# Channel sums of a layer norm added up on VectorE ahead of two statistics matmuls, in a streaming encoder

### What does this kernel compute?

```python
def layer(x, conv_hist, ...):
    u, v, ga, bv, bg, gb = split(x @ w_in)              # 1024 -> 6 x 512
    v = layer_norm(gelu(v), a_ln_g, a_ln_b)
    y_a = gelu(u) * spatial_gating(v) * silu(ga)        # 128-position chunks, 8 head groups
    a = bv * sigmoid(bg)
    c = depthwise_causal_conv(conv_hist, a, width=31) + b_conv_b
    y_b = silu(layer_norm(c, b_ln_g, b_ln_b)) * silu(gb)   # norm over the 512 channels
    y = concat(y_a, y_b) @ w_out
    return layer_norm(ALPHA * x + y, post_ln_g, post_ln_b)
```

### Which lines change?

ScalarE no longer writes the bf16 copy, and writes the squares as f32. VectorE adds the four channel blocks of `cT` and those of the squares in f32, six additions of 128x512 a unit; the last two write bf16. Each of the two statistics groups becomes a single matmul of that sum. The additions stand in VectorE's program before the last of the four layer norms of the unit before (`dve_norm`), and each pair waits for the block that it adds. `csq` becomes four f32 rows, which later also serve as the scratch `tmpd`; `csum` lies in its second row, and the running sum of `cT` in `rstd_b`.

```diff
@@ -216,6 +216,7 @@
         s_vf = sem("vf")
         s_vfd = sem("vfd")
         s_rs = sem("rs")
+        s_cadd = sem("cadd")
         s_cn = sem("cn")
         s_cs = sem("cs")
         s_um = sem("um")
@@ -238,8 +239,7 @@
         Sb = sb("Sb", [128, 16, 540], BF16)
         sgb = sb("sgb", [128, 4, TT])
         cT = sb("cT", [128, 4, TT])
-        cbf = sb("cbf", [128, 4, TT], BF16)
-        csq = sb("csq", [128, 4, TT], BF16)
+        csq = sb("csq", [128, 4, TT])
         mean_sb = sb("mean_sb", [128, TT])
         rstd_b = sb("rstd_b", [128, TT])
         nt_a = sb("nt_a", [128, TT])
@@ -271,8 +271,8 @@
         avb_f = [yT[:, 2 * l:2 * l + 2, :].rearrange("p k t -> p (k t)").bitcast(F32) for l in range(DEPTH)]
         vbb = [yT[:, 4 + l, :] for l in range(DEPTH)]
         junk = nt_a[:].bitcast(BF16).rearrange("p (b t) -> p b t", t=TT)
-        half = lambda t, h: t[:, 2 * h:2 * h + 2, :].rearrange("p m t -> p (m t)").bitcast(F32)
-        tmpd = [half(cbf, 0), half(cbf, 1), half(csq, 0), half(csq, 1)]
+        tmpd = [csq[:, m, :] for m in range(4)]
+        csum = csq[:, 1, :].bitcast(BF16).rearrange("p (b t) -> p b t", t=TT)
         ostage, avg_s, avb_s = tTt[0:NS, 0, :], tTt[0:NS, 1, :], tTt[0:NS, 2, :]
         vnx = vn[:, 1:3, :].rearrange("p b t -> p (b t)").bitcast(F32)
 
@@ -364,13 +364,11 @@
                 ins.then_inc(s_grp, 1)
 
         def pe_stats(e, un):
-            for kind, src in [("mean", cbf), ("sq", csq)]:
+            for b, kind in enumerate(["mean", "sq"]):
                 key = (un.n, kind, 0)
                 pe_free(e, key)
-                e.wait_ge(s_ev["A"], pb.empty((un.n, "conv", 3)))
-                for m in range(4):
-                    ins = e.matmul(bank(key)[:, 0:un.T], lhsT=onesb[:], rhs=src[:, m, 0:un.T], start=(m == 0), stop=(m == 3))
-                ins.then_inc(s_grp, 1)
+                e.wait_ge(s_cadd, 6 * un.n + 5 + b)
+                e.matmul(bank(key)[:, 0:un.T], lhsT=onesb[:], rhs=csum[:, b, 0:un.T], start=True, stop=True).then_inc(s_grp, 1)
 
         def pe_bias(e):
             for l in range(DEPTH):
@@ -509,8 +507,7 @@
                 key = (n, "conv", m)
                 e.wait_ge(s_grp, pb.full(key))
                 e.activation(out=cT[:, m, 0:T], in_=bank(key)[:, 0:T], func=AF.Identity, bias=cbc(l, m), scale=1.0)
-                e.activation(out=csq[:, m, 0:T], in_=bank(key)[:, 0:T], func=AF.Square, bias=cbc(l, m), scale=1.0)
-                e.activation(out=cbf[:, m, 0:T], in_=bank(key)[:, 0:T], func=AF.Identity, bias=cbc(l, m),
+                e.activation(out=csq[:, m, 0:T], in_=bank(key)[:, 0:T], func=AF.Square, bias=cbc(l, m),
                              scale=1.0).then_inc(s_ev["A"], 1)
 
         def act_mean(e, un):
@@ -652,7 +649,7 @@
             e.scalar_tensor_tensor(out=xr[:PT, :], in0=xr[:PT, :], scalar=prs[:PT, j:j + 1], in1=pbb[:PT, :],
                                    op0=ALU.mult, op1=ALU.add).then_inc(s_xo, 1)
 
-        def dve_out(e, un):
+        def dve_out(e, un, nxt=None):
             n, PT = un.n, un.pt
             for j in range(un.nj):
                 for n2 in range(2):
@@ -667,6 +664,8 @@
                     e.wait_ge(s_pg, 16 * 2 * (un.layer + 1))
                 if j:
                     dve_norm(e, un, j - 1)
+            if nxt is not None:
+                dve_csum(e, nxt)
             dve_norm(e, un, un.nj - 1)
 
         def dve_nav(e, un):
@@ -695,6 +694,24 @@
                         ins = e.scalar_tensor_tensor(out=alast[:, m, s, :], in0=b_tanh(un, m)[:, c0 + w - 32:c0 + w], scalar=1.0,
                                                      in1=bank(key)[:, c0 + w - 32:c0 + w], op0=ALU.add, op1=ALU.mult)
                 ins.then_inc(s_ev["D"], 1)
+
+        def dve_csum(e, un):
+            n, T = un.n, un.T
+            c = lambda m: cT[:, m, 0:T]
+            q = lambda m: csq[:, m, 0:T]
+            acc = rstd_b[:, 0:T]
+            a0 = 6 * n
+            e.wait_ge(s_ev["A"], pb.empty((n, "conv", 1)))
+            e.tensor_tensor(out=acc, in0=c(0), in1=c(1), op=ALU.add).then_inc(s_cadd, 1)
+            e.tensor_tensor(out=q(0), in0=q(0), in1=q(1), op=ALU.add).then_inc(s_cadd, 1)
+            e.wait_ge(s_ev["A"], pb.empty((n, "conv", 2)))
+            e.wait_ge(s_cadd, a0 + 2)
+            e.tensor_tensor(out=acc, in0=acc, in1=c(2), op=ALU.add).then_inc(s_cadd, 1)
+            e.tensor_tensor(out=q(0), in0=q(0), in1=q(2), op=ALU.add).then_inc(s_cadd, 1)
+            e.wait_ge(s_ev["A"], pb.empty((n, "conv", 3)))
+            e.wait_ge(s_cadd, a0 + 4)
+            e.tensor_tensor(out=csum[:, 0, 0:T], in0=acc, in1=c(3), op=ALU.add).then_inc(s_cadd, 1)
+            e.tensor_tensor(out=csum[:, 1, 0:T], in0=q(0), in1=q(3), op=ALU.add).then_inc(s_cadd, 1)
 
         def dve_rstd(e, un):
             n, T = un.n, un.T
@@ -768,7 +785,7 @@
                     dve_yb(e, units[n - 1])
                     dve_vbn(e, un)
                     dve_vshift(e, un)
-                    dve_out(e, units[n - 1])
+                    dve_out(e, units[n - 1], un)
                     dve_sgu(e, un)
                     dve_rstd(e, un)
                     dve_cnorm(e, un)
@@ -784,6 +801,7 @@
                     dve_vbn(e, un)
                     dve_vshift(e, un)
                     dve_bias_operands(e)
+                    dve_csum(e, un)
                     dve_bias(e)
                     dve_rstd(e, un)
                 dve_cnorm(e, un)
```

### What does the profiler show before the change?

One profiled execution on the slowest core, in us unless ns is written; L12 is line 12 of the kernel. 1 busy time (PEld: TensorE's weight loads), 2 busy tenths in 40 slices (PEclk: granted clock), 3 DMA queues, 4 the chain that ended last, 5 costly groups with the idle time before them and its releaser, 6 DMA issues.

```text
span 2241.1 us, 42669 instructions; the slowest of 8 cores (2231.6 to 2241.1 us)
## 1 busy us (share of the span) xinstructions
PE 2137.8 (95%) x14256; PEld 984.5 (44%) x14256; DVE 1392.7 (62%) x2167; ACT 1092.6 (49%) x2007; POOL 874.7 (39%) x1271
## 2 busy tenths in 40 slices
PE   6599999999889999999999999999988999999995
PEld 2244444444434444444444444444444444444442
DVE  2366666676556666667576667656674666676666
ACT  2354545555445454555444455544454544555443
POOL 1234433443423444344344334424440443343344
PEclk9799999999999999999999999999999999999997
DMA  9866455445636655646997443434236444434431
GB/s 160 162 153 146 107 132 134 124 125 138 116 88 153 146 113 126 134 123 144 191 181 172 116 119 106 130 115 134 72 110 120 109 110 116 116 107 134 116 87 68
DMA packets 209447, 283.09 MB, mean 126 GB/s; under 512 B 94224, under 2 KB 162192, under 8 KB 205392
## 3 DMA queue, kind: packets, MB, share of 16 engines
q1 hardware_dynamic: 191920, 229.24, 38.6%
q0 software_dynamic: 17312, 51.12, 14.2%
HBM read 140.20 MB, written 85.54 MB: 101 GB/s over the span
## 4 chain that ended last, share of the span: by engine, by line
PE 90%; SPq 3%; DMA 3%; DVE 2%; issue 1%; POOL 1%; ACT 1%; POOLq 0%; DVEq 0%; ACTq 0%
PE pb L329 47%; PE pb L422 19%; PE pb L362 10%; PE pb L341 10%; SPq L973 3%; PE pb L372 3%; PE pb L406 1%; DMA Sb<-a2T 1%; DMA w_gb<-wb 1%; DVE xres L649 0%; POOL psc L834 0%; POOL yT L874 0%; DVE xres L663 0%; DVE yT L643 0%; DVE csq L753 0%
## 5 line engine op out<-in xcount | busy, mean ns | idle before, releaser
L422 PE MATMUL pb<-w_o,yT 128*128 128x512 bf16 x2080 | 461.6, 383 | 12.6 <-POOL yT L874 10.2
L663 DVE SCALAR_TENSOR_TENSOR xres<-xres,pb 128x512 f32<-128x512 f32 (+1 forms) x260 | 173.1, 684 | 352.3 <-PE pb L422 352.3
L478 ACT ACTIVATE nt_a<-xres 128x512 bf16<-128x512 f32 (+1 forms) x260 | 162.6, 626 | 365.4 <-DVE xres L663 365.4
L422 PEld LDWEIGHTS pb<-w_o,yT 128*128 128x128 bf16 x2080 | 205.2, 99 | 262.9 <-issue 23.2
L832 POOL TENSOR_TENSOR psc<-pst 128x2 f32<-128x2 f32 x130 | 85.7, 659 | 565.8 <-ACT nt_a L478 565.6
L867 POOL TENSOR_TENSOR tT<-tT,tmpa 128x512 f32<-128x512 f32 x128 | 171.3, 1364 | 336.0 <-ACT tmpa L562 336.0
L362 PE MATMUL pb<-Sb,Wst 128*32 128x512 bf16 (+1 forms) x4352 | 236.1, 376 | 37.9 <-DMA Sb<-a2T 37.9
L329 PE MATMUL pb<-xT,w_bg 128*128 128x512 bf16 (+1 forms) x1088 | 234.9, 375 | 17.4 <-DMA w_bg<-wb 17.4
L499 ACT ACTIVATE sgb<-pb 128x512 f32<-128x512 f32 x128 | 76.4, 597 | 358.8 <-PE pb L329 358.8
L649 DVE SCALAR_TENSOR_TENSOR xres<-xres,psc,pg 128x1024 f32<-128x1024 f32 x130 | 167.4, 1288 | 121.2 <-POOL prs L845 119.3
L329 PE MATMUL pb<-xT,w_bv 128*128 128x512 bf16 (+1 forms) x1088 | 230.9, 370 | 8.1 <-DVE cbf L753 7.2
(11 more groups left out here) (102 smaller groups left out, 2680.1 us busy)
## 6 DMA issues: line engine op xcount, KB each, us to landing
Sb<-a2T SPq DMA_DIRECT2D x512, 135.0 KB, 3.4
xres<-xp SPq DMA_DIRECT2D x64, 512.0 KB, 8.5
x1f<-xres SPq DMA_DIRECT2D x64, 512.0 KB, 3.0
xres<-x1f SPq DMA_DIRECT2D x64, 512.0 KB, 7.2
yp<-xres SPq DMA_DIRECT2D x64, 512.0 KB, 2.9
x1b<-xres POOLq DMA_DIRECT2D x64, 256.0 KB, 4.5
xT<-xpT POOLq DMA_DIRECT2D x15, 1024.0 KB, 8.8
w_o<-wb POOLq DMA_DIRECT2D x4, 1024.0 KB, 20.3
```

The source lines that it names most:

```text
L422: ins = e.matmul(bank(key)[:un.pt, :], lhsT=yT[:, k, 128 * j:128 * j + un.pt], rhs=W["o0" if n2 == 0 else "o1"][:, k, :], start=(k == 0), ...
L478: e.activation(out=junk[:PT, n2, :], in_=xres[j][:PT, 512 * n2:512 * n2 + 512], func=AF.Square, accum_out=pst[:PT, j, 1, n2:n2 + 1]).then_ ...
L663: e.scalar_tensor_tensor(out=xres[j][:PT, 512 * n2:512 * n2 + 512], in0=xres[j][:PT, 512 * n2:512 * n2 + 512], scalar=ALPHA, in1=bank(key) ...
```

### What were the times without the change?

| | before |
|---|---|
| time, median of 3 runs | 2243.24 us (2242.21 to 2508.07) |
| profiled execution, its time | 2242.62 us |
| its span, slowest core | 2241.1 us (cores: 2231.6 to 2241.1) |
| granted TensorE clock, slowest core | 0.980 of full speed |
| TensorE matmul busy | 2137.8 us (95%) |
| VectorE busy | 1392.7 us (62%) |
| ScalarE busy | 1092.6 us (49%) |
| GpSimd busy | 874.7 us (39%) |
| TensorE's part in the chain that ended last | 90% |
| busy time of the two statistics groups | 33.6 + 33.6 us |

### What did the forecast say?

The prediction took TensorE, busy for 95% of the span, to bound the kernel where the change acts. Its sum was 2243 - 41.5 (full units) + 4 (sample units) = 2206 us, with a range of 2196 to 2223.

### Faster or slower?

Run time went down by 1.3%.

The changed kernel took 2212.61 us at the median, the kernel before 2243.01 us on the same chip: ratio 0.9865, 95% interval [0.9848, 0.9883], a gain of 30.4 us or 1.35%. The time lies in the range that was given, 6.6 us above the likeliest value.

What follows compares the result with a forecast made beforehand.

Steps and rivals of the forecast that it cites:

- The rival that the prediction put first: Additions and later layer norm make TensorE wait about 2 us at gating or next output projection every unit; about 2265 us.
- Six matmuls less, 1.30 us a unit: TensorE statistics: two of eight matmuls stay, saving six eighths of 1.73 us in 32 full units, 41.5 us in all.
- The additions hide in an ordinary unit: VectorE: six additions, 4.1 us a unit, sums ready near 1033, before TensorE asks at 1036.2 less what it gained.
- Four microseconds for the sample units: Two sample units: statistics already wait, chained additions come behind a layer norm; about 2 us lost each, 4 us in all.
- The layer norm two or three microseconds later: VectorE: the last layer norm comes two or three microseconds later, mostly into time in which VectorE waited.
- The last unit: Final full unit, with the output projection behind it: counted among the 32 full units, each losing 1.30 us.

### Why was the prediction right in its mechanism, and 6.6 us low?

**Main cause.** The kernel gained 30.4 us because TensorE, which sets the pace, runs two statistics matmuls in a unit where it ran eight. A full unit went from 65.23 to 63.93 us, and the 25 ordinary units, those away from the two ends, the sample units and the change of layer, together lost 32.5 us. With the additions kept and eight matmuls put back, full units took 65.23 us again; with two matmuls and no additions at all, and ScalarE's copy still there, 63.93 us. The change of work on VectorE (117.9 us more) and on ScalarE (75.5 us less) did nothing for an ordinary unit. The rival that the prediction put first, a wait of about 2 us at the gating or the next output projection in every unit and an end at 2265 us, did not come: an ordinary unit is shorter by exactly the six matmuls.

**Six matmuls less, 1.30 us a unit: right.** The forecast took six eighths of the 1.73 us that eight statistics matmuls took, and the trace shows 1.30. The Trainium skill, page "TensorE: Matmul & The Clock Gate", section "Back-to-back issue gap", gives N/2.4 + 2.5 ns as the spacing of an isolated matmul at the upper clock, 215.8 ns for 512 columns, and an estimate from it is 1.3 us for six; the trace agrees, with 32 matmuls of the `v` block from 1341.68 to 1348.60, 216 ns each. For a sustained stream the same section of the Trainium skill gives about 131 ns, which isn't borne out here: these 32 follow each other without a gap.

**The additions hide in an ordinary unit: right.** They were expected to be ready 3.7 us after the start of the `v` block (near 1033 on the old timeline); measured, the last one ended 3.6 us after it and 3.3 us before the matmuls that read it. VectorE's waits ahead of the layer norm (121.2 to 55.1 us), the `v` statistics (94.5 to 11.5) and the gating (32.3 to 0.1) took up the additions and the later norm; at the gating none of it is left.

**Four microseconds for the sample units: the total came out, the reason only in part.** The two sample units and the full unit behind each together took 1.7 us more, where the matmuls would have saved 2.6 in the two full ones, so 4.3 us were lost. What the forecast had in mind is there, but smaller than the 2 us a sample unit that it took: TensorE asks for the statistics at once and waited 4.3 us for the chain of additions, where it had waited 3.1 us for ScalarE, so 1.2 us more in each and 2.4 in both:

```profile
1652.76 1.28 DVE L649 SCALAR_TENSOR_TENSOR xres<-xres,prs,pbb 128x1024 f32<-128x1024 f32 x1
...
1655.02 0.22 DVE L714 TENSOR_TENSOR csq<-csq 128x64 bf16<-128x64 f32 x1
...
1655.25 0.51 PE L371 MATMUL pb<-csq,onesb 128*128 128x64 bf16 x2 [4.28 <-DVE csq L714]
```

These lines are the changed kernel's timeline in the second sample unit: the sums stand behind a layer norm that ends at 1654.04, and the matmuls behind the last sum. The other 1.9 us are not explained. With the additions beside eight matmuls the wait was 4.3 us too, yet the four units took 1.6 us less than before; with two matmuls and no additions they took only 1.2 us less, and with the old statistics put back in the sample units 0.1 us more, so that 2.7 us were missing without an addition in them. One pair of these units differs by up to 6 us between the cores of a run. That the total came so near to 4 us is partly luck.

**The layer norm two or three microseconds later, "mostly into time in which VectorE waited": right in an ordinary unit, and this step failed at the layer change.** The last layer norm of an ordinary unit, before and after:

```profile
1031.65 1.28 DVE L652 SCALAR_TENSOR_TENSOR xres<-xres,prs,pbb 128x1024 f32<-128x1024 f32 x1
...
1346.59 1.28 DVE L649 SCALAR_TENSOR_TENSOR xres<-xres,prs,pbb 128x1024 f32<-128x1024 f32 x1
```

It ended 3.65 us after the start of the `v` block before and 6.19 us after it now, 2.5 us later. In the last unit of layer one it came 5.1 us later on core 1: there it had been done 0.85 us before the `v` block started, and behind the additions it has to wait for the last convolution block as everywhere. And the forecast looked at VectorE and not at what else waits for that norm. In this unit GpSimd's queue holds the bf16 store of the normed rows and behind it the weight loads of layer two, so the load of `w_gb` came 4.0 to 8.1 us late over the eight cores. The transfer engines are busy without a break there (share 0.97 to 1.01 on core 1), the shuffled convolution input came late, TensorE waited 2.5 to 5.6 us for it, and the convolution behind the wait took 8.5 to 9.6 us where 7.1 is usual. This unit and the next took 138.2 us, where 134.8 before and 1.30 us less in each would have made 132.2: 6.0 us lost. With the layer norm put ahead of the additions in that unit alone, they took 133.2 us, so 5.0 of the 6.0 us are the order of the norm and the additions. It seems to take the faster pace as well: with two matmuls and no additions, so at the full pace but with the norm on time, the two units took 132.5 us, and with the late norm at the old pace 135.8, 1.0 us more than before, which the scatter of the cores doesn't resolve. Which of the transfers behind the late norm holds up the convolution input was not tested.

**The last unit: missed, 2.3 us.** It was counted as one more unit at 1.30 us less, and took 92.2 us where it took 91.2. No next unit's input blocks stand between its gating and its output projection, so TensorE waits there for GpSimd, 10.2 us before and 11.8 us after. With two matmuls and no additions it still took 91.3 us: less time on TensorE becomes more wait, 11.2 to 11.6 us there. So the 1.3 us were not gained. The other 1.0 us come with the additions, since putting them beside eight matmuls also gave 92.2 us; why they lengthen this unit was not taken apart further.

The sum: 32 full units at 1.30 us are 41.6 us; less 6.0 at the layer change, 2.3 in the last unit and 4.3 around the sample units, that leaves 29.0 us, where the cores gained 29.1 on average (2236.0 to 2206.9). The terms are all measured on the same units, so this says that nothing else is missing, not that each cause is shown. The forecast had the first and the last of these terms, and nothing for the other two.

### What carries over to other kernels?

In the units where TensorE ran without gaps, the saving on it was worth the spacing of the matmuls taken away, and the work moved to another engine was free because its result was ready before it was asked for; read that distance (3.3 us here) in the timeline. Then check the units at the edges separately: the first, the last, the odd-shaped ones and the change of weights. An instruction that may be late on its own engine can still head a queue of transfers elsewhere, and one reordered unit there was worth 5 us of a 30 us change.

### What did the runs show of the hardware that was not expected?

The wait of TensorE at the layer change cost more than its length. Windows of the changed kernel on core 1 around the layer change (us, busy by engine, granted clock, share of the transfer engines, GB/s):

```profile
1121.60:1135.60 14.00, 13.98 (x65) 6.17 (x63) 7.85 (x15) 4.82 (x13) 5.55 (x13) 1.00 1.01 210
1135.60:1140.40 4.80, 0.00 (x0) 0.03 (x1) 3.92 (x7) 1.33 (x4) 3.56 (x7) 0.81 0.97 254
1140.40:1149.90 9.50, 9.49 (x129) 4.34 (x130) 2.57 (x4) 3.80 (x6) 4.13 (x8) 0.74 0.75 197
1149.90:1156.80 6.90, 6.90 (x36) 3.13 (x33) 5.91 (x9) 4.23 (x6) 0.88 (x3) 1.00 0.09 34
```

TensorE ran at its upper level (2.4 GHz) up to 1135.6, then stood still for 4.8 us, and the granted clock of the convolution behind it was 0.74, a mix of 1.2 and 2.4 GHz: 9.55 us for 7.09 in an undisturbed unit, so the wait of 4.8 us cost 7.3. Not every wait did that: in unit 16 of the same core the convolution waited 3.18 us and then took 7.09. The transfer engines show a share of 0.97 to 1.01 up to the end of the wait.

The additions also slowed GpSimd's small statistics steps. One of them, before and after:

```profile
L839 POOL TENSOR_SCALAR psc<-psc 128x1 f32<-128x1 f32 x130 | 29.0, 223 | 21.4 <-POOL psc L837 21.4
...
L857 POOL TENSOR_SCALAR psc<-psc 128x1 f32<-128x1 f32 x130 | 36.9, 284 | 21.4 <-POOL psc L855 21.4
```

GpSimd's busy time rose from 874.7 to 910.7 us. With the additions beside eight matmuls it was 906.1 us, with two matmuls and no additions 875.5, so it goes with the additions. Both instructions read their inputs from the on-chip memory SBUF, and they overlap in time. The Trainium skill, page "SBUF — State Buffer", section "Who interferes with whom", says that a VectorE instruction with both inputs in SBUF contends with a GpSimd instruction that reads it; the direction agrees, and ordinary units lost nothing by it.
